# Feed-forward weights in loads of 2 MB, gate and up with rows of 16 KB, in a hybrid attention and feed-forward block

### Which function is being tuned?

```python
mod = silu(c) @ w_ada + b_ada                 # w_ada: D x 6D, sh1, sc1, gt1, sh2, sc2, gt2
h = rms_norm(x, g_mix_pre) * (1 + sc1) + sh1
p = h @ w_in                                  # queries, keys, values and the conv's columns
oa, ob, oc = global attention, windowed attention with a sink, gated short conv
y = concat([oa, ob, oc]) @ w_out              # D x D
x = x + gt1 * rms_norm(y, g_mix_post)
h2 = rms_norm(x, g_ffn_pre) * (1 + sc2) + sh2
f = (silu(h2 @ w_gate) * (h2 @ w_up)) @ w_down    # D x F, D x F, F x D
x = x + gt2 * rms_norm(f, g_ffn_post)
```

### What does the change do?

Gate and up have two groups of columns instead of three. In the first (0 to 4095) a load is one chunk with rows of 16 KB, 2 MB, and the matmuls write four PSUM banks. In the second (4096 to 5631) a load holds two chunks with rows of 6 KB, 1.5 MB. A load of w_down holds two chunks with rows of 8 KB, 2 MB; the last two chunks stay four loads of 0.5 MB. From the first load of gate on, the ring has seven buffers of 16 KB per partition, of which three are left from `U_D + 14` on. The four last loads go to buffers of their own, the first two once the second last load of 2 MB has been used, the other two once the last one has been used (`LAST_SLOTS`). Some tiles move to make room, and the copies, turns and products of `hid` go by the new groups.

```diff
...
@@ -41,10 +42,13 @@
 U_ATT = U_C + 8
 U_G = U_O + KC
 
-GROUPS = ((0, 2048), (2048, 2048), (4096, 1536))
-U_D = U_G + 2 * KC * len(GROUPS)
-
-U_LAST = U_D + FFN // P - 2
+GROUPS = ((0, 4096, 1, 4), (4096, 1536, 2, 2))
+
+GATE_AT, UP_AT = (U_G, U_G + 2 * KC), (U_G + KC, U_G + 2 * KC + KC // 2)
+U_D = U_G + 3 * KC
+
+DOWN = FFN // P
+U_LAST = U_D + DOWN // 2 - 1
 U_END = U_LAST + 4
 
 EDGE_TILE = 2
...
@@ -86,12 +89,15 @@
 
 WIDE = 5
 WIDE_LAST = [max(u for u in range(U_KV) if u % WIDE == n) for n in range(WIDE)]
-SLOT_LIVES = ([(s, U_KV, U_END, WIDE_LAST[s // 2]) for s in range(5)] +
-              [(s, U_KV, U_D + 29 - 4 * n, WIDE_LAST[s // 2]) for n, s in enumerate((5, 6, 7))] +
+SLOT_LIVES = ([(s, U_KV, U_G, WIDE_LAST[s // 2]) for s in range(8)] +
               [(s, U_KV + 1, U_A + 3, "x_used") for s in (16, 17)] + [(s, U_KV + 1, U_Q, "x_used") for s in (14, 18, 19)] +
-              [(s, U_Q + 2, U_D + 17 - 4 * n, "kv_used") for n, s in enumerate((11, 12, 13))] +
-              [(9, U_Q + 3, U_D + 5, "ada_first_used")] +
-              [(s, U_O + 6, U_D + 1, "attended") for s in (14, 15)] + [(s, U_G + 2, U_D, "gate_used") for s in (8, 10)])
+              [(s, U_Q + 2, U_G, "kv_used") for s in (11, 12, 13)] + [(9, U_Q + 3, U_G, "ada_first_used")] +
+              [(s, U_O + 6, U_G, "attended") for s in (14, 15)])
+
+BROAD_LIVES = ((20, U_LAST, (0, 1)), (21, U_LAST, (2, 3)), (22, U_LAST, (4, 5)), (23, U_D + 14, (6, 7)),
+               (24, U_D + 10, (12, 13)), (25, U_D + 6, "gate_used"), (26, U_D + 2, "h2_made"))
+
+LAST_SLOTS = ((9, U_LAST - 2), (11, U_LAST - 2), (14, U_LAST - 1), (15, U_LAST - 1))
 
 
 ADA_AT_COLS = 50
...
@@ -145,12 +151,23 @@
     place = {item: n for n, item in enumerate(STREAM)}
     place["w", U_END] = len(STREAM)
     gates = {"x_used": used["w", KC - 2], "kv_used": used["w", U_Q - 1], "ada_first_used": used["w", U_A + 2],
-             "attended": used["w", U_ATT + 7], "gate_used": used["w", U_O + 2]}
+             "attended": used["w", U_ATT + 7], "gate_used": used["w", U_O + 2], "h2_made": used["w", U_G - 1] + 4}
     lives = [[s, place["w", first] - 1, place["w", end], ("life", gate),
               gates[gate] if gate in gates else used["w", gate]] for s, first, end, gate in SLOT_LIVES]
     for n, item in enumerate(STREAM):
         if item[0] == "w" and item[1] < U_KV:
             continue
+        if item == ("w", U_G):
+            ends = {v[0]: v[3] for v in lives}
+            for s, end, halves in BROAD_LIVES:
+                if halves in gates:
+                    gate, when = halves, gates[halves]
+                else:
+                    gate = max(ends[half][1] for half in halves)
+                    when = used["w", gate]
+                lives.append([s, n - 1, place["w", end], ("life", gate), when])
+            for (s, gate), u in zip(LAST_SLOTS, range(U_LAST, U_END)):
+                lives.append([s, place["w", u] - 1, place["w", u] + 1, ("life", max(gate, ends[s][1])), used["w", gate]])
         life = min((v for v in lives if v[1] < n < v[2]), key=lambda v: v[4])
         s, _free, _, last, _when = life
         fills[s] = fills.get(s, 0) + 1
@@ -208,7 +225,9 @@
 
         stage_at = ([R_STAGE + 8192 * n for n in range(5)] + [R_HL + 8192 * n for n in range(4)] + [R_ACC1, R_ACC] +
                     [R_T + 16384, R_T, R_T + 8192, R_X + 32768, R_RAWB] + [R_X + 8192 * n for n in range(4)])
-        stage = [sb(f"stage{n}", [P, 2048], at) for n, at in enumerate(stage_at)]
+        broad_at = [R_STAGE + 16384 * n for n in range(4)] + [R_T, R_STAGE + 65536, R_X]
+        stage = ([sb(f"stage{n}", [P, 2048], at) for n, at in enumerate(stage_at)] +
+                 [sb(f"broad{n}", [P, 4096], at) for n, at in enumerate(broad_at)])
         wide = [sb(f"wide{n}", [P, 2 * D], R_STAGE + 16384 * n) for n in range(WIDE)]
         acc = sb("acc", [P, 2048], R_ACC)
         acc_first = sb("acc_first", [P, 2048], R_ACC1)
...
@@ -311,7 +330,7 @@
         v_out = a["w_out"].rearrange("(k p) n -> p k n", p=P)
         v_gate = a["w_gate"].rearrange("(k p) n -> p k n", p=P)
         v_up = a["w_up"].rearrange("(k p) n -> p k n", p=P)
-        v_down = a["w_down"].rearrange("(k p) n -> p k n", p=P)
+        v_down = a["w_down"].rearrange("(j i p) n -> p j i n", p=P, i=2)
 
         first_in = sem("first_in")
         const_in = sem("const_in")
@@ -463,6 +482,8 @@
                     sp.wait_ge(o_done, len(TILES))
                 elif n == "gate_used":
                     sp.wait_ge(g_row, 2)
+                elif n == "h2_made":
+                    sp.wait_ge(h2_t, 2)
                 to = stage[s]
                 load = lambda dst, src: sp.dma_start(dst, src).then_inc(stage_in[s], 16)
                 if kind == "a":
@@ -479,15 +500,18 @@
                     load(to[:, 0:QC], v_in[:, k, n:n + QC])
                 elif u < U_G:
                     load(to[:, :], v_out[:, u - U_O, :])
+                elif u < GATE_AT[1]:
+                    g, k = divmod(u - U_G, KC)
+                    load(to[:, :], (v_gate, v_up)[g][:, k, 0:2 * D])
                 elif u < U_D:
-                    g, k = divmod(u - U_G, KC)
-                    n, width = GROUPS[g // 2]
-                    load(to[:, 0:width], (v_gate, v_up)[g % 2][:, k, n:n + width])
+                    g, q = divmod(u - GATE_AT[1], KC // 2)
+                    src = (v_gate, v_up)[g][:, 2 * q:2 * q + 2, 2 * D:FFN]
+                    load(to[:, 0:3 * HALF].rearrange("p (i n) -> p i n", i=2), src)
                 elif u < U_LAST:
-                    load(to[:, :], v_down[:, u - U_D, :])
+                    load(to[:, :].rearrange("p (i n) -> p i n", i=2), v_down[:, u - U_D, :, :])
                 else:
                     b, k = divmod(u - U_LAST, 2)
-                    src = v_down[:, U_LAST - U_D + k, :].rearrange("p (h b n) -> p h b n", h=2, b=2)[:, :, b, :]
+                    src = v_down[:, DOWN // 2 - 1, k, :].rearrange("p (h b n) -> p h b n", h=2, b=2)[:, :, b, :]
                     load(to[:, 0:HALF].rearrange("p (h n) -> p h n", h=2), src)
             for n in range(2):
                 sp.wait_ge(o_made, n + 1)
...
@@ -978,16 +1002,15 @@
                 link(nc.vector.tensor_tensor(to, turned_pairs(PS[:, X1_BANK + n, :], 4), wide(gain[:, 2, :])[:, c], ALU.mult))
                 nc.vector.tensor_tensor(to, to, wide(mod2[:, 0, :])[:, c], ALU.add).then_inc(h2_t, 1)
 
-            for g, (first, width) in enumerate(GROUPS):
-                n = width // 4
-                dve.wait_ge(unit_used, U_G + 2 * KC * (g + 1))
-                if g:
-                    dve.wait_ge(up_turned, g)
-                nc.vector.tensor_copy(both[1][:, 0:2 * n].rearrange("p (b n) -> p b n", b=2), PS[:, HID_BANK[1]:HID_BANK[1] + 2, 0:n])\
+            for g, (first, width, _chunks, banks) in enumerate(GROUPS):
+                n, bank = width // (2 * banks), HID_BANK[g][1]
+                dve.wait_ge(unit_used, (GATE_AT + (U_D,))[g + 1])
+                dve.wait_ge(gate_turned, g + 1)
+                nc.vector.tensor_copy(both[:, 0:banks * n].rearrange("p (b n) -> p b n", b=banks), PS[:, bank:bank + banks, 0:n])\
                     .then_inc(up_kept, 1)
                 dve.wait_ge(up_turned, g + 1)
                 dve.wait_ge(gate_done, g + 1)
-                n0, c0, c1 = HID_TURN[1] * BANK, first // P, (first + width) // P
+                n0, c0, c1 = bank * BANK, first // P, (first + width) // P
                 nc.vector.tensor_tensor(chunk_pairs(hid[:, c0:c1, :]), turned_pairs(psf[:, n0:n0 + width // 2], width // 256),
                                         turned_pairs(sg[:, 0:width // P, :].rearrange("p c t -> p (c t)"), width // 256), ALU.mult)\
                     .then_inc(hid_done, 1)
@@ -1011,12 +1034,12 @@
                 pe.wait_ge(stage_in[s], 16 * FILL["w", u])
                 return stage[s]
 
-            def halves(bank, x, w, width, start, stop):
-
-                n = width // 4
-                for b in range(2):
+            def halves(bank, x, w, width, start, stop, banks=2):
+
+                n = width // (2 * banks)
+                for b in range(banks):
                     for h in range(2):
-                        c = 2 * n * h + n * b
+                        c = banks * n * h + n * b
                         last = mm(PS[half_rows(h), bank + b, 0:n], x, w[:, c:c + n], start=start, stop=stop)
                 return last
 
@@ -1254,44 +1277,52 @@
             turn_x1()
 
             def turn_both(b, g):
+
                 pe.wait_ge(up_kept if b else gate_kept, g + 1)
-                if g:
-                    pe.wait_ge(hid_done if b else gate_done, g)
-                else:
-                    pe.wait_ge(h2_t, 2)
                 for i in range(GROUPS[g][1] // 256):
-                    n = HID_TURN[b] * BANK + P * i
-                    last = nc.tensor.transpose(psf[:, n:n + P], both[b][:, P * i:P * i + P], ident[:])
```

(96 more changed lines are left out.)

### What does the profiler show before the change?

The page is one execution under the profiler, slowest core; times in us unless marked ns, Lnnn a source line. Parts: engine busy times, 40 slices in busy tenths (PEclk is TensorE's granted clock), DMA queues, the critical chain, the costliest instruction groups (busy, mean ns, idle before and its releaser), DMA issues.

```text
span 901.3 us, 6358 instructions; the slowest of 8 cores (892.4 to 901.3 us)
## 1 busy us (share of the span) xinstructions
PE 631.7 (70%) x2725; PEld 226.7 (25%) x2725; DVE 213.5 (24%) x218; ACT 98.9 (11%) x153; POOL 21.7 (2%) x27
## 2 busy tenths in 40 slices
PE   1467469999779767688786867666767666666665
PEld 0122114434245323135221412121112221111111
DVE  0011014676657573247212100010001000000001
ACT  1642017000000021133101000000000010000000
POOL 3000001000500000000000000000000000000000
PEclk9786758999879779999999899999999999999999
DMA  8999999999999999999999999999999999999995
GB/s 273 324 344 343 344 303 317 333 331 343 338 333 337 336 328 341 327 335 328 346 333 345 341 338 341 344 344 331 341 339 347 336 337 341 336 347 337 327 343 182
DMA packets 47227, 298.17 MB, mean 331 GB/s; under 512 B 5164, under 2 KB 6872, under 8 KB 20576
## 3 DMA queue, kind: packets, MB, share of 16 engines
q1 hardware_dynamic: 46160, 296.80, 97.4%
q10 hardware_dynamic: 656, 0.95, 0.4%
q0 software_dynamic: 384, 0.03, 0.0%
HBM read 297.23 MB, written 0.52 MB: 330 GB/s over the span
## 4 chain that ended last, share of the span: by engine, by line
DMA 84%; PE 9%; SPq 3%; DVE 2%; ACT 1%; issue 0%; ACTq 0%; DVEq 0%
DMA stage<-in_w_up 17%; DMA stage<-in_w_in 15%; DMA stage<-in_w_down 13%; DMA stage<-in_w_ada 13%; DMA wide<-in_w_ada 11%; DMA stage<-in_w_gate 10%; DMA stage<-in_w_out 4%; PE PS L1020 3%; SPq L467 3%; PE PS L1070 3%; DMA rows<-in_b_ada 2%; PE PS L1042 1%; PE PS L1109 1%; DVE acc L778 1%; DVE acc_gate L778 1%; PE PS L1247 0%
## 5 line engine op out<-in xcount | busy, mean ns | idle before, releaser
L1020 PE MATMUL PS<-stage,h 128*64 128x512 f32 (+1 forms) x768 | 171.6, 573 | 83.4 <-DMA stage<-in_w_up 45.9
L1070 PE MATMUL PS<-stage,xT 128*128 128x512 f32 x320 | 150.9, 634 | 21.8 <-DMA stage<-in_w_in 20.8
L1020 PE MATMUL PS<-stage,hid 128*64 128x512 f32 x336 | 81.4, 605 | 45.6 <-DMA stage<-in_w_down 45.6
L1020 PEld LDWEIGHTS PS<-stage,h 128*64 128x64 f32 x768 | 48.3, 137 | 203.4 <-DMA stage<-in_w_up 78.5
L1070 PEld LDWEIGHTS PS<-stage,xT 128*128 128x128 f32 x320 | 64.5, 204 | 106.9 <-issue 88.0
L1042 PE MATMUL PS<-wide,silp 128*32 128x512 f32 x256 | 48.7, 900 | 42.9 <-DMA wide<-in_w_ada 42.0
L778 DVE SCALAR_TENSOR_TENSOR acc<-stage,sil,acc 128x2048 f32<-128x2048 f32 x30 | 70.5, 2350 | 31.0 <-DMA stage<-in_w_ada 29.4
L986 DVE COPY both<-PS 128x1024 f32<-128x1024 f32 (+1 forms) x3 | 3.4, 1136 | 243.4 <-PE PS L1020 243.4
L1020 PEld LDWEIGHTS PS<-stage,hid 128*64 128x64 f32 x336 | 20.5, 136 | 105.5 <-DMA stage<-in_w_down 78.2
L1020 PE MATMUL PS<-stage,own 128*64 128x384 f32 x128 | 29.2, 588 | 18.0 <-DMA stage<-in_w_in 18.0
L778 DVE SCALAR_TENSOR_TENSOR acc_gate<-stage,sil,acc_gate 128x2048 f32<-128x2048 f32 x15 | 35.3, 2352 | 20.5 <-DMA stage<-in_w_ada 20.3
(11 more groups left out here) (171 smaller groups left out, 325.5 us busy)
## 6 DMA issues: line engine op xcount, KB each, us to landing
stage<-in_w_ada SPq DMA_DIRECT2D x64, 1024.0 KB, 26.8
stage<-in_w_down SPq DMA_DIRECT2D x42, 1024.0 KB, 21.3
wide<-in_w_ada SPq DMA_DIRECT2D x16, 2048.0 KB, 29.4
stage<-in_w_gate SPq DMA_DIRECT2D x32, 1024.0 KB, 33.5
stage<-in_w_up SPq DMA_DIRECT2D x32, 1024.0 KB, 34.0
stage<-in_w_in SPq DMA_DIRECT2D x32, 768.0 KB, 24.4
stage<-in_w_out SPq DMA_DIRECT2D x16, 1024.0 KB, 33.6
stage<-in_w_gate SPq DMA_DIRECT2D x16, 768.0 KB, 27.2
```

Source lines behind the costliest of these rows:

```text
L1020: last = mm(PS[half_rows(h), bank + b, 0:n], x, w[:, c:c + n], start=start, stop=stop)
L1070: last = mm(PS[:, bank, :], xT[:, k, P * t:P * t + P], w[:, BANK * i:BANK * i + BANK], start=(k == 0), stop=(k == KC - 1))
```

### How fast was the old version?

| what | value |
|---|---|
| time, median of 3 runs (lowest to highest) | 906.26 us (905.79 to 909.33) |
| the profiled execution's own time, its span | 903.45 us, 901.3 us (core 6; all cores 892.4 to 901.3) |
| busy: TensorE, VectorE, ScalarE | 70%, 24%, 11% of the span |
| bytes read by the core, mean rate | 297.23 MB, 330 GB/s |
| chain that ended last | DMA 84%, TensorE 9%, SyncE's queue 3% |
| weights of the feed-forward part in that chain | w_up 17%, w_down 13%, w_gate 10% |
| last matmul of w_out ends, first of gate starts | 490.2 us, 503.3 us |
| last matmul ends, end of the span | 893.8 us, 901.3 us |

### Did it help?

The edit hardly moved the run time (+0.29%).

The changed kernel takes 908.27 us (median; 905.87 to 912.63) against 905.79 us for the kernel before on the same chip, ratio 1.0029 with a 95% interval of 1.0019 to 1.0039. The forecast was 905.5 us, a touch faster. So it is 2.5 us slower, small but clear of the noise. The profiled execution's slowest core is core 3, with a span of 905.7 us.

What follows compares the result with a forecast made beforehand. The prediction took the loads to bound the kernel in the feed-forward stretches (DMA share 0.99 to 1.00). It summed 906.3 - 4.4 + 3.8 = 905.7 us and predicted 905.5 us, with a range of 900.5 to 910.

Steps and rivals of the forecast that it cites:

- the cost of the end: After the last full load: 10.0 us instead of 6.15 to the last matmul, so 3.8 us more.
- both gains: Feed-forward loads: 2.9 us from gate and up, 1.5 us from fewer loads elsewhere, about 4.4 us in all.
- the rows of 16 KB: Gate and up, columns 0 to 4095: loads at 345 GB/s instead of 340 on 67.1 MB, 2.9 us less.
- half as many loads in w_down and the last columns: w_down and last 1536 columns: gain if part of the cost is per load; at most 3.3 us, 1.5 us counted.
- The pause before the feed-forward part: TensorE's pause of some 13 us: free buffers hold 35 us of loads, so nothing was counted.

### Why was the prediction wrong?

The forecast was 905.5 us, 0.8 us faster than before; measured were 908.27 us, 2.5 us slower than the kernel before on the same chip. The direction was missed by the sizes of three terms: the cost of the end was put too low and both gains too high. That the end would cost and the rows of 16 KB would gain was named rightly.

The main cause of the slowdown is that the last loads start too late. The changed kernel lets the last two of the four final loads of 0.5 MB start only once the matmuls of the last 2 MB load are done, and the first two once the load before it is used. With that one condition moved so that all four follow the last 2 MB load at once, the kernel took 904.68 us, 3.6 us less. Its last sixteen matmuls waited for no load on the slowest core, and from the start of the last 2 MB load's matmuls to the end of the last matmul it took 7.4 us on average over the cores instead of 12.0.

- **The end was said to cost 3.8 us more; it cost about 5.8.** This is the term that decided. From the start of the last full load's matmuls, the step was 3.9 us of matmuls, 5 us until the last load lands, and 1.1 us of matmuls, 10.0 us in all against 6.15 before. Measured are 12.0 us on average over the cores (6.25 before). The matmuls of the full load took 3.65 us. On a core that is plain to read, the last two loads were there 4.5 and 6.0 us after they were let go, not 3.5 and 5, and the last four matmuls ran at a granted clock of 0.50 and took 1.97 us instead of 1.08; the sum had no lower clock in it. On five of the eight cores the last matmuls were slowed in this way. On the slowest core the four loads took 4.1 to 6.0 us from issue to landing. The Trainium skill, "DMA: Bandwidth & Descriptors", Anatomy of one DMA, gives about 2 us fixed plus the bytes over 436 GB/s for one load issued by GpSimd; for 0.5 MB that is an estimate of 3.2 us. The loads here, issued by SyncE while all eight cores loaded, took longer than that, 4.1 us at the least on the slowest core.
- **Gate and up were said to gain 2.9 us; the rate gives 2.2.** The reading was right that loads of 2 MB with rows of 16 KB run faster, and it is shown: issued as two loads of 1 MB with rows of 8 KB into the same buffers, the stretch fell back to 340 GB/s on all cores and the kernel took 910.35 us, 2.1 us more (a size that is unsure, as the intervals of the two ratios touch). The rate reached 343.9 GB/s on average over the cores where it had been 340.1; 67.1 MB take 195.1 us instead of 197.3.
- **Another 1.5 us were put in for half as many loads in w_down and the last columns; at most 0.3 us came.** Between 670 and 735 us, where the last columns are loaded, the rate was 338.6 GB/s instead of 337.4, worth 0.3 us on 25.2 MB. In w_down nothing came. Five buffers of 2 MB in w_down gave 340.1 GB/s between 735 and 860 us, the kernel before 340.0 with loads of 1 MB and the same rows of 8 KB. With three buffers, as the change has it, it was 336.0 GB/s, which over 125 us is 1.5 us lost, and the forecast had no term for that. How much of it is due to the ring is unsure: two more kernels with the same three buffers had 333.9 and 339.0 GB/s in this stretch, and the one with w_down put back had 338.8.
- **The pause before the feed-forward part was said to cost nothing, and that held.** Between 470 and 520 us, where TensorE pauses, the DMA share was 1.00 on average over the cores (0.99 before), and the rate 343 GB/s (342 before).

Read at one point, the start of the last full load's matmuls, the two halves add up. It came 1.9 us earlier on average over the cores (881.4 instead of 883.3 us), where the forecast's gains would have made it 4.4 us; the stretch after it was 5.8 us longer, where the forecast had 3.8. That is 3.9 us, and the mean span of the cores rose by 4.0 us (897.0 to 901.0 us). These are the figures of the two profiled executions, which took 903.45 and 907.54 us, 4.1 us apart; the medians are only 2.5 us apart, so the terms are as large as this only in that pair.

Two rivals were tried and do not carry it. A ring too shallow for w_down: with five buffers of 2 MB instead of three the rate rose by 1.2%, but the time was 909.74 us, since the four last loads still waited for the matmuls. Whether a deeper ring would help once they start early was not run. TensorE's lower clock through w_down: between 735 and 885 us it was the same (0.91 on average) in the kernel whose last loads start early, and that one won the 3.6 us. What this lower clock costs besides, by releasing buffers later, was not separated. With w_down put back to loads of 1 MB and gate and up left as changed, the kernel took 903.70 us. Whether the 1.0 us between that and 904.68 us is real stays open: the intervals of the two ratios, 0.9958 to 0.9985 and 0.9972 to 1.0013, overlap.

### What carries over to other kernels?

In a kernel that streams weights, count the end apart from the stream: what can no longer be hidden is the use of the last load, plus a full issue-to-landing time for every load that waits for that use. Larger loads raise the first, so let the last, small loads wait for a free buffer and never for the use of the large load before them. A higher rate in the stream (1.1% here on 67 MB, some 2 us) is quickly spent on such an end (3.6 us), and more buffers in the ring did not help while the last loads were tied to the use of the others.

### What did the runs show of the hardware?

- Rows of 16 KB in loads of 2 MB gave 343.9 GB/s per core in gate and up with eight cores loading (340.0 with rows of 8 KB in their place). In w_down rows of 8 KB gave 340 GB/s whether 1 MB or 2 MB went into a load (340.0 before, 340.1 with a ring of five). So here the length of the row and not the size of the load goes with the rate, though no run changed the row alone.
- On the slowest core, a load of 0.5 MB issued with at most three others of 0.5 MB under way took 4.1 to 6.0 us to land.
- TensorE's granted clock went down as the units became larger. In the stretch of w_down from 735 to 860 us it was 0.996 on average with pieces of 1 MB, and 0.90 with pieces of 2 MB; with w_down put back to pieces of 1 MB it was 0.98. Between the larger pieces TensorE also paused longer, and which of the two the clock follows was not separated. The same sixteen matmuls took 3.65 us at the full clock and up to 5.35 us where it fell.
